# Gate logits in stacked bf16, and half of the attention's band masks moved from PE to VectorE

## The diff under test

The masks of the second score step are no longer added on PE; after the exponential VectorE multiplies the probabilities with a 0/1 band, and PV waits for that. The gate logits become one bf16 matmul over 128 rows, with the gate's values and weights each split into three bf16 parts on VectorE; the bias moves into ScalarE's exponential. The gate's own projection makes 128 rows (8 copies of 16) in place of 16. Beside that, orders change: the last x tiles are normalised and transposed in the halo steps and no longer among the output steps; in the first units k's projection and `keys` come ahead of the next logits and `sums`; some loads and waits are moved.

```diff
 def scores(b, st):
...
-        pe.matmul(xb, lhsT=m.ident, rhs=msk, start=True, stop=False, skip_group_check=True)
-        pe.matmul(yb, lhsT=m.ident, rhs=msk, start=True, stop=False, skip_group_check=True)
+        if st == 0:
+            pe.matmul(xb, lhsT=m.ident, rhs=msk, start=True, stop=False, skip_group_check=True)
+            pe.matmul(yb, lhsT=m.ident, rhs=msk, start=True, stop=False, skip_group_check=True)
...
 def pv(b, st, which):
...
-        pe.wait_ge(s["ex"], e + 1)
+        if st == 0:
+            pe.wait_ge(s["ex"], e + 1)
+        else:
+            pe.wait_ge(s["masked"], 2 * b.m + which + 1)
...
 def dve_turns(nc, m, s, lo, hi):
...
             norm_tile(a.n + a.m, a.kt, a.n, 0, "k_free")
             if a.halo:
                 rotary(a)
+        if c is not None:
+            msk = m.cbf[:, 384:640] if c.prev_halo else m.cbf[:, 128:384]
+            for which in range(2):
+                x = 4 * c.m + 2 + which
+                pt = m.PT[x % 4].rearrange("p (k t) -> p k t", t=256)
+                v.wait_ge(s["ex"], x + 1)
+                v.tensor_tensor(out=pt, in0=pt, in1=msk.unsqueeze(1).to_broadcast([128, 2, 256]), op=ALU.mult).then_inc(
+                    s["masked"], 1)
...
         for c in range(8):
-            mm = pe.matmul(bank[0:16, :], lhsT=m.Wgl[:, c, :], rhs=hs[c], start=(c == 0), stop=(c == 7))
+            mm = pe.matmul(bank, lhsT=m.Wglr[:, c, :], rhs=hs[c], start=(c == 0), stop=(c == 7))
...
-        pe.matmul(m.banks[0], lhsT=m.w2aug[:, h * 128:(h + 1) * 128], rhs=m.glr, start=True, stop=True).then_inc(
+        pe.matmul(m.banks[0], lhsT=m.w2s[:, h * 128:(h + 1) * 128], rhs=m.glr, start=True, stop=True).then_inc(
...
+    def weight_parts():
...
+        v.tensor_copy(out=high, in_=m.w2rep).then_inc(s["w2part"], 1)
...
+        v.tensor_tensor(out=m.ef[0], in0=m.w2rep, in1=high, op=ALU.subtract).then_inc(s["w2part"], 1)
...
+    def gate_parts(g, bank):
...
+        v.wait_ge(s["glr"], g + 1)
+        v.tensor_tensor(out=rest[64:128, :], in0=bank[64:128, :], in1=m.glr[64:128, :], op=ALU.subtract).then_inc(
+            s["glrd"], 1)
+        v.wait_ge(s["glrd"], g + 1)
+        v.tensor_copy(out=m.glr[64:128, :], in_=rest[64:128, :]).then_inc(s["glrb"], 1)
+        v.wait_ge(s["glrb"], g + 1)
+        v.tensor_tensor(out=m.glr[96:128, :], in0=rest[96:128, :], in1=m.glr[96:128, :], op=ALU.subtract).then_inc(
+            s["glrc"], 1)
...
     for u in range(16):
+        keys(u)
         sums(u + 1)
-        keys(u)
+        if u % 4 == 2:
+            gate_parts(u // 4 + 1, m.banks[4])
...
```

## The program it belongs to

```python
h = _rmsnorm(x, norm_g[i])
qa, ka, va, za, qg, kg, vg, glr, zg, gate_a, gate_b = jnp.split(h @ w_in[i], split_idx, axis=-1)
att = _dilated_attention(qa, ka, va, pos, qk_norm_q[i], qk_norm_k[i])
lin = _gla(qg, kg, vg, glr, ...)      # logit = glr @ w_g2 + b_g; lg = log_sigmoid(logit) / 16
y = sigmoid(gate_a) * ((att * silu(za)) @ w_pa) + sigmoid(gate_b) * ((lin * silu(zg)) @ w_pb)
x = x + y @ w_out[i]
x = x + (p[i] @ w_ple[i]) * sigmoid(_rmsnorm(x, ple_norm_g[i]) @ w_ple_gate[i])
# attention: query i sees keys i-j, j = 0..128, of its residue class
s = jnp.where(in_band & exists, q @ k.T * hd ** -0.5, -inf); pr = jnp.exp(s - max)
```

## Baseline

| | |
|---|---|
| time, median of 3 | 1258.16 us |
| the profiled execution's own time | 1256.85 us |
| its span on the slowest core | 1255.3 us |
| PE busy | 1167.3 us (93%) |
| VectorE (DVE) busy | 724.0 us (58%) |
| ScalarE (ACT) busy | 603.0 us (48%) |
| PE on the chain that ended last | 78% |
| 40 to 115 us: PE / DVE busy, granted clock | 62.1 / 58.0 of 75 us, 0.89 |
| 178 to 285 us: PE / DVE busy | 98.2 / 67.2 of 107 us |
| 345 to 555 us (dilation 16): PE / DVE busy | 204.0 / 139.7 of 210 us |
| 555 to 660 us (dilation 4): PE / DVE busy | 102.6 / 66.1 of 105 us |
| 660 to 840 us (dilation 1): PE / DVE busy | 170.7 / 118.2 of 180 us |

### Profiler output for the unedited kernel

How to read it: one execution, slowest core, us unless ns; L and a number is a source line. 1 busy time by engine, 2 the same in 40 slices (tenths; PEclk the granted TensorE clock), 3 DMA queues, 4 the chain that set the end, 5 groups by cost and what they waited for, 6 DMA issues and landing times.

```text
span 1255.3 us, 24755 instructions; the slowest of 8 cores (1250.2 to 1255.3 us)
## 1 busy us (share of the span) xinstructions
PE 1167.3 (93%) x7347; PEld 608.1 (48%) x7488; DVE 724.0 (58%) x1436; ACT 603.0 (48%) x1387; POOL 78.6 (6%) x121
## 2 busy tenths in 40 slices
PE   3787998999889999999999999979999999999897
PEld 1333444445456666655555555534444444445443
DVE  3778436666876666666666666743333333346665
ACT  3666437677645555556555555533321212135522
POOL 1000000100010000000000000030003111000011
PEclk9888999999999999999999999999999999999999
DMA  8664102420033100022201543190026855014133
GB/s 209 150 153 122 47 23 54 74 47 26 28 60 64 27 14 15 10 48 52 48 19 39 119 103 86 45 98 1 13 88 73 93 71 63 1 51 134 52 130 122
DMA packets 73520, 83.83 MB, mean 67 GB/s; under 512 B 34320, under 2 KB 59152, under 8 KB 73392
## 3 DMA queue, kind: packets, MB, share of 16 engines
q0 software_dynamic: 53472, 42.51, 21.6%
q1 hardware_dynamic: 19920, 39.73, 10.1%
HBM read 95.30 MB, written 16.84 MB: 89 GB/s over the span
## 4 chain that ended last, share of the span: by engine, by line
PE 78%; DVE 8%; issue 6%; ACT 6%; DMA 1%; DVEq 1%; ACTq 0%; SPq 0%; POOL 0%; POOLq 0%
PE bank L465 24%; PE bank L920 9%; PE bank L879 7%; PE bank L915 4%; PE bank L962 4%; PE bank L934 4%; PE bank L726 3%; PE bank L704 2%; PE bank L516 2%; PE bank L913 2%; PE bank L483 2%; PE bank L510 2%; PE bank L635 2%; PE bank L645 1%; PE bank L509 1%
## 5 line engine op out<-in xcount | busy, mean ns | idle before, releaser
L465 PE MATMUL bank<-wbuf,hTo 128*128 128x512 bf16 x1107 | 260.0, 379 | 5.7 <-DVE kqn L1349 2.6
L465 PEld LDWEIGHTS bank<-wbuf,hTo 128*128 128x128 bf16 x1152 | 129.3, 119 | 96.9 <-issue 3.0
L1056 ACT ACTIVATE PT<-bank 128x512 bf16<-128x512 f32 x192 | 104.2, 595 | 42.7 <-PE bank L518 42.4
L920 PE MATMUL bank<-hTo,wfc 128*128 128x512 bf16 x497 | 117.9, 379 | 0.8
L1335 DVE TENSOR_REDUCE ssq<-sqs 128x8 f32<-128x512 f32 x117 | 79.9, 683 | 60.7 <-ACT sqs L1045 54.7
L1219 ACT ACTIVATE sg<-bank 128x512 f32<-128x512 f32 x64 | 38.2, 597 | 152.0 <-PE bank L920 152.0
L879 PE MATMUL bank<-hTo,wbuf 128*128 128x512 bf16 x374 | 82.5, 379 | 1.8 <-DVE uaT L1415 0.9
L465 PE MATMUL bank<-wbuf,hTh 128*128 128x512 bf16 x323 | 81.0, 392 | 0.9 <-issue 0.2
L920 PEld LDWEIGHTS bank<-hTo,wfc 128*128 128x128 bf16 x512 | 50.1, 98 | 60.4
L1348 DVE TENSOR_TENSOR tr<-bank,rs 128x128 f32<-128x128 f32 x117 | 34.1, 292 | 70.4 <-ACT rs L1005 61.2
L1645 DVE TENSOR_TENSOR sg<-bank,sg 128x512 f32<-128x512 f32 x32 | 22.1, 692 | 85.0 <-ACT sg L1219 85.0
(11 more groups left out here) (214 smaller groups left out, 2083.4 us busy)
## 6 DMA issues: line engine op xcount, KB each, us to landing
wbuf<-w_in POOLq DMA_DIRECT2D x26, 512.0 KB, 5.7
xt<-xs SPq DMA_DIRECT2D x18, 512.0 KB, 4.5
xr<-xs SPq DMA_DIRECT2D x16, 512.0 KB, 3.5
out<-of POOLq DMA_DIRECT2D x16, 512.0 KB, 2.9
scr<-ost SPq DMA_DIRECT2D x32, 130.0 KB, 1.7
nat<-scr SPq DMA_DIRECT2D x32, 130.0 KB, 2.6
scru<-ubst POOLq DMA_DIRECT2D x16, 256.0 KB, 2.3
hTh<-scru SPq DMA_DIRECT2D x16, 256.0 KB, 3.4
```

The source lines that it names most:

```text
L465: mm = pe.matmul(m.banks[tile % 3], lhsT=m.hsrc(b.L0, 128, b.d, c), rhs=W[:, c, :], start=(c == 0), stop=(c == 7))
L920: mm = pe.matmul(B[2 * p + 1], lhsT=wt[:, goff + c, :], rhs=m.hTo[:, c, tok], start=(c == 0), stop=(c == 7))
L1056: act.activation(out=m.PT[e % 4], in_=m.banks[4 + which], func=AF.Exp, scale=0.125).then_inc(s["ex"], 1)
```

## Expected

The prediction took PE to set the attention's time, with VectorE a loop close behind. 1258 us plus 131 for late masks minus 18 for the gated part gave 1371 us, 8 times in 10 between 1318 and 1405.

## On the chip

The edit cost 12.3% of the run time.

The changed kernel is slower: 1.1232 times the time before, 95% interval [1.1212, 1.1251]. That is 1413 us: four executions took 1412.34 to 1414.69 us. (Two others, which lift the median of the first four to 1441.38 us, had a lower clock on the cores of one die and are left out of the ratio.)

What follows compares the result with a forecast made beforehand.

Steps and rivals of the forecast that it cites:

- Reading VectorE's order against PE's order: Attention: mask products stand behind VectorE's other work of the turn, so PE's second PV step waits and never regains it.
- The 21 us of mask matmuls taken off PE: Attention: the 96 matmuls taken away, 0.216 us each, fall into PE's waits and give nothing.
- without a gap of note: Attention: VectorE was said to run each turn's q tile, rotary, k sums and k tile with no notable gap.
- The sum: Attention: PV lateness added over turns of dilation 16, 4 and 1, 126 to 152 us together, 131 taken.
- The price of the late masks: Second PV step of the attention: late masks cost 126 to 152 us together; 131 us was taken.
- lateness: forecast: Attention: second PV step later in 16 turns of dilation 16, 16 of dilation 4 (four like 16, twelve like 1), 16 of 1.
- Dilation 1: Attention, 16 turns of dilation 1: second PV step ends 2.0 to 2.5 us later each, 32 to 40 us.
- The gain of the bf16 logits: Gated part: logits fall from 1.13 to 0.216 us each, 29 us of PE, of which 18 us were counted.
- three operations per group: Gated part: VectorE gets three more operations per group, about 14 us in all, a reason to count only 18 us.

## Review

### Why the forecast had the mechanism right and the size too small

**The main cause.** The kernel went from 1258 to 1413 us because PE waits, at the second PV step of every block of the attention, for mask products that stand behind nearly all of VectorE's work of that turn. The waits sum to 122.6 us. With the masks of the second step added on PE again, and everything else of the change kept, the kernel takes 1251.39 us and the attention 458.5 us, as before the change. With the products left on VectorE but put ahead of the k tile's product and the rotary it takes 1274.01 us. So 139 us of the loss hang on the place of the products in VectorE's order. Of the 23 us that were left against the masks on PE, nearly all lie with dilation 16 and 4, where PE still waited; with dilation 1 a turn then took 8.40 us in place of 8.51, so the move to VectorE as such need not cost anything. That an earlier place would bring back the rest was not shown.

**Reading VectorE's order against PE's order: right.** The forecast said that the masks come out behind the rotary of the halo tile (dilation 16) and behind the k tile (dilation 1), while the PV matmuls that need them stand ahead of the q projection with which VectorE's next turn starts, so that the wait cannot be made good. The traces show just that: waits of 3.5 to 3.9 us with dilation 16 and of 1.6 to 2.0 us in most turns with dilation 1. The 21 us of mask matmuls taken off PE were said to bring nothing, since they lie ahead of the wait; the turns of dilation 1 bear it out (below: the late end of a mask product gives all of their growth). One reading was off without consequence: VectorE was said to work through its turn without a gap of note, but it stood still four times for 0.6 to 1.0 us in the ten microseconds of dilation 16 that were read. The sum used the ends of its instructions, which include those gaps.

**The price of the late masks: 131 us forecast, 161.4 us measured. This is the step that failed.** The sum counted by how much PV comes late, turn by turn, and let PE work at its old pace behind each wait. It does not: behind a wait of 3.9 us the granted clock reads 0.50 to 0.54 for 3.4 us, which is the lower of its two levels, 1.2 GHz (readings above 0.50 are of stretches that do not begin just where it falls), and 24 projections take 6.2 to 6.9 us where they took 5.19. A pair of turns with dilation 16 went from 11.59 to 16.98 us, 5.4 us more, against 3.5 to 4.1 forecast. With PE kept busy through the waits by matmuls that serve nothing, and the masks as late as ever, the clock stays at 0.99, the pair takes 15.34 us (3.75 more than before, inside what was forecast) and the kernel 1377.9 us. So the lateness itself costs 125.7 us in the attention, close to the 131 forecast, and the clock 35.7 us on top, for which the sum had no term. By dilation, each stage from its first PV matmul to that of the next (the last to the last PV matmul), in us:

| | before | changed | changed, PE kept busy | lateness: forecast | lateness: measured | clock |
|---|---|---|---|---|---|---|
| dilation 16 | 188.1 | 272.0 | 247.1 | 56 to 66 | 59.0 | 24.9 |
| dilation 4 | 142.7 | 193.1 | 181.4 | 38 to 46 | 38.7 | 11.7 |
| dilation 1 | 127.6 | 154.7 | 155.6 | 32 to 40 | 28.0 | -0.9 |

So the lateness lay inside the forecast with dilation 16 and 4, and 4 to 12 us below it with dilation 1; the clock is the term that was missing.

The Trainium skill's page "TensorE: Matmul & The Clock Gate", section "Why this matters for your kernels", advises against long idle gaps between bursts of matmuls, because the array falls back to its lower clock. These traces agree: the 24 projections behind each long wait with dilation 16 took 6.2 to 6.9 us in place of 5.19.

**Dilation 1 was priced too high.** Forecast 2.0 to 2.5 us per turn, measured 1.7 (10.19 us a turn, 112.13 us over 11, against 8.51). The forecast put two whole mask products, 0.42 to 0.69 us each, behind the end of the k tile; but PV starts when the first of them is done, and that is 0.47 us behind the k tile (it ends at 907.80, PV starts at 908.27). The k tile used to end at 739.43 and PV to start at 738.21; with 0.47 us on top that makes 1.7 us, the growth of the turn. So nothing of the 0.43 us of mask matmuls that PE is spared in a turn came back. The clock held in all but the first and the last of these turns: eight projections behind a wait of 1.6 us took 1.89 us on the timeline, as before. For the product's length the Trainium skill's page "VectorE: DVE Perf Modes", section "What auto-detection actually checks", says that a product of two tensors goes two elements at a time when all of them are 16-bit and read in steps of one. The 417 ns here against 691 ns of a product of the same size with f32 operands, one of them in PSUM, agree in direction: 0.60 of the time, not half.

**The gain of the bf16 logits: 18 us forecast, 2.6 us by the first PV matmul.** The 32 logits fell to one bf16 pass each, as forecast (36.1 to 12.5 us of PE's busy time). But the first transposes came 6.4 us later (20.4 for 14.0), and the first stretch, up to the sums over the halo rows, took 3.2 us more in spite of cheaper logits; only the halo steps (7.8 us) and the output steps (4.4 us) paid. The late start comes from VectorE, which reaches its first x tile late: in the trace it waits 9.15 us for the gate's small weight slices, which it copies ahead of the x tiles. With the masks back on PE, copying them later brought the first transposes from 20.2 to 18.0 us only; then the norm's gains are what is late. The first stretch is one in which VectorE is busy 96 of 113 us, and the change puts three operations per group (14.4 us in all, as forecast) between the gate's projection and the logits: PE waits 5.9 us for the last of them. That this is what ate the gain of the first stretch was not tried. Behind the attention the kernel was 3.0 us faster, which the sum did not have. Which of the moved orders gave what was not tried apart.

Together: 30 us too little for the masks and 12 us too much for the gated branch (18 against 2.6 + 3.0) make up the 42 us between 1371 and 1413.

### What to carry to other kernels

Before moving work from the busiest engine to one with idle time, look up where in the other engine's order it will stand, and what of the first engine's order waits for it: 36 us of products on an engine that was 58% busy cost 161 us in one place and 24 us a few places earlier. Price a wait of PE by the matmuls behind it too, not only by its length; where PE must stand for some microseconds in each turn, its clock is part of the bill. And when a change has several parts, time it without each: here the rest was a gain of 0.7% that the masks hid.

### What the runs showed of the hardware that was not expected

Useless matmuls made the kernel faster: 402 more of 512 columns in the waits took it from 1413 to 1377.9 us. The clock did not go by the length of a wait alone. With dilation 16, 3.4 us at 0.50 followed each of the waits of 3.5 to 3.9 us. With dilation 4, the 3.4 us behind a wait of 2.34 us (from 748.06 us of the trace) read 0.50, and those behind a wait of 3.32 us (from 664.04) read 1.00. With dilation 1 the projections behind waits of 1.6 us ran at full pace, but 3.4 us at 0.50 (from 847.05) came after one of 1.83 us. Behind the 1.27 us that the added matmuls left with dilation 16, PE ran at full pace. What decides it between was not settled.
